# Gates and branches of a hybrid decoder's last stage as Strassen products of half blocks

**Trace summary.** One profiled execution on the slowest core, in us unless ns is written; L12 is line 12 of the kernel. 1 busy time (PEld: TensorE's weight loads), 2 busy tenths in 40 slices (PEclk: granted clock), 3 DMA queues, 4 the chain that ended last, 5 costly groups with the idle time before them and its releaser, 6 DMA issues. The chain is left out here.

```text
span 2133.9 us, 37578 instructions
## 1 busy us (share of the span) xinstructions
PE 2027.9 (95%) x16009; PEld 1369.6 (64%) x16009; DVE 871.0 (41%) x2209; ACT 577.6 (27%) x1477; POOL 133.0 (6%) x148
## 2 busy tenths in 40 slices
PE   8899999999999999999999998598889999999998
PEld 5566767676766667566777766455766666666543
DVE  4546464655646463115566666244220100010012
ACT  3323232332423232004444454232520000000000
POOL 1001010010101010000000000122310000000000
PEclk9999999999999999999999999799989999999999
DMA  4101011111101020320000000886954121110021
GB/s 143 40 22 42 21 43 30 43 31 32 51 22 42 2 92 10 109 72 21 11 11 11 1 11 1 292 319 247 377 192 153 46 54 38 34 34 0 0 79 54
DMA packets 121743, 151.20 MB, mean 71 GB/s; under 512 B 27971, under 2 KB 105195, under 8 KB 113052
## 3 DMA queue, kind: packets, MB, share of 16 engines
q1 hardware_dynamic: 110724, 76.78, 12.6%
q0 software_dynamic: 10864, 72.16, 9.2%
HBM read 136.83 MB, written 16.26 MB: 72 GB/s over the span
## 5 line engine op out<-in xcount | busy, mean ns | idle before, releaser
L870 PE MATMUL g_ps<-hT,W 128*128 128x352 f32 x1440 | 492.7, 470 | 0.2
L870 PEld LDWEIGHTS g_ps<-hT,W 128*128 128x128 f32 x1440 | 250.3, 191 | 100.3 <-ACT g_zh L723 4.0
L2665 DVE SCALAR_TENSOR_TENSOR m_sg<-m_sg,m_ps 128x352 f32<-128x352 f32 x48 | 25.0, 522 | 360.4 <-PE m_ps L2605 360.4
L1678 PE MATMUL p_ps<-hT,Wpair 128*128 128x352 f32 x384 | 128.2, 462 | 1.3 <-DMA Wpair<-in_w_in_dram 0.7
L2631 ACT ACTIVATE m_sg<-m_ps 128x352 f32<-128x352 f32 x48 | 22.3, 464 | 386.7 <-PE m_ps L2598 386.7
L2617 PE MATMUL m_ps<-m_Wo,m_mixed 128*128 128x512 f32 (+1 forms) x288 | 124.0, 592 | 1.4 <-DVE m_mixed L2668 1.4
L2598 PE MATMUL m_ps<-hT,Wgates 128*128 128x352 f32 x384 | 117.2, 464 | 1.5 <-DVEq L2654 1.5
L2598 PE MATMUL m_ps<-hT,m_Wgates 128*128 128x352 f32 x384 | 115.6, 459 | 0.0
L2598 PEld LDWEIGHTS m_ps<-hT,Wgates 128*128 128x128 f32 x384 | 73.7, 192 | 42.8 <-DVEq L2654 1.7
L2598 PEld LDWEIGHTS m_ps<-hT,m_Wgates 128*128 128x128 f32 x384 | 73.0, 190 | 40.6
L2617 PEld LDWEIGHTS m_ps<-m_Wo,m_mixed 128*128 128x128 f32 (+1 forms) x288 | 52.0, 181 | 73.1 <-issue 73.1
(11 more groups left out here) (422 smaller groups left out, 3334.5 us busy)
## 6 DMA issues: line engine op xcount, KB each, us to landing
W<-in_w_in_dram SPq DMA_DIRECT2D x32, 512.0 KB, 3.8
n_x<-in_x_prompt_dram SPq DMA_DIRECT2D x8, 512.0 KB, 7.5
g_S<-in_state_gdn_dram SPq DMA_DIRECT2D x8, 512.0 KB, 5.2
out_dram<-g_S POOLq DMA_DIRECT2D x8, 512.0 KB, 3.8
Wpair<-in_w_in_dram SPq DMA_DIRECT2D x16, 256.0 KB, 3.7
Wgates<-in_w_in_dram SPq DMA_DIRECT2D x8, 512.0 KB, 5.0
m_Wgates<-in_w_in_dram SPq DMA_DIRECT2D x8, 512.0 KB, 4.5
m_Wo<-in_w_out_dram SPq DMA_DIRECT2D x1, 4096.0 KB, 15.1
```

The lines of the kernel that those rows point to most:

```text
L870: ins = pe.matmul(ps[:, k.bank, 0:w], W[:, c_, kt, :], hT[:, kt, t0:t0 + w], start=kt == 0, stop=kt == KT - 1)
L1678: ins = pe.matmul(ps[:, fill_bank(n), 0:w], W[:, "qz".index(x), kt, :], hT[:, kt, t0:t0 + w], start=kt == 0, stop=kt == KT - 1)
L2665: v.scalar_tensor_tensor(ts[x], ts[x], 1.0, ps[:, k.bank, 0:w], ALU.add, ALU.mult).then_inc(b_emptied, 1)
```

**Old kernel.**

| | us |
|---|---|
| median of 3 runs | 2142.03 |
| their range | 2138.86 to 2146.52 |
| span of the profiled execution, first to last instruction | 2133.9 |
| PE busy in that span | 2027.9 (95%) |
| stage_merge up to `mixed`, first matmul to the first of the output projection | 1602.51 to 2003.39 |
| output projection | 2003.39 to 2127.36 |

**Computes.**

```python
gate_a, gate_b = jnp.split(jax.nn.sigmoid(merge), 2, axis=-1)      # merge = h @ w_in[:, 5928:7976]
mixed = (gate_a * jnp.einsum('bte,ed->btd', o_a, w_branch_a)       # o_a: 1024 wide
         + gate_b * jnp.einsum('bte,ed->btd', o_b, w_branch_b))    # o_b: 512 wide
x_new = x + jnp.einsum('btd,de->bte', mixed, w_out)
y = rmsnorm(x_new, final_gain)
```

**Change tried.** The eight column blocks of thirds become 16 pairs (MERGE_PAIRS), in three phases: four pairs for branch A, four for branch B, eight for the gates. A pair is a 2 x 2 block product: two column blocks of outputs (for branches 2m and 2m + 1; for the gates gate A and gate B of one block) by two halves of 528 tokens, and the depth is halved too. Strassen's algorithm in Winograd's form makes the four output blocks from seven products, of sums and differences of blocks, in place of eight. A product is two accumulation groups of 264 tokens (QUARTER) in two banks side by side; four such double banks go around.

- PE multiplies 7 products x 2 quarters x 4 matmuls (2 for branch B) in a pair, and waits for the sums where a product needs them.
- POOL makes the four weight sums S1 to S4 of each pair (128 x 512 elements each, 256 for branch B), and the activation sums of h and of o_b (th_ready, tb_ready; 128 x 2112 and 128 x 1056 elements each).
- DVE makes the activation sums of o_a at the stage's start (ta_ready), four pieces of 1056 elements and two of 2112, and combines the products: seven additions of 528 elements in a pair. In the gates' phase it also does the mix of each block one pair late (two 528-wide and one 1056-wide multiplication, one 1056-wide addition).
- ACT copies the first product out of PSUM, and does the four tanhs of a gate pair in SBUF.
- SP loads a pair's weights (load_merge_pair) into slots of WS0 or WS1 once the pair two before has been multiplied: two DMAs of 512 KB, or four of 128 KB for branch B. In stage_sample it now loads pair 0 alone (1 MB). w_out comes in three pieces after pair 9's weights, into space that earlier phases are done with (oBT, TA and a tile of its own); the x tiles come into WS0 while the last pair runs.
- The output projection does seven of the eight depth tiles of its first two halves before it waits for the last block of `mixed`; after that it is as before.

```diff
+MERGE_PAIRS = [("a", m) for m in range(KT // 2)] + [("b", m) for m in range(KT // 2)] + [("g", j) for j in range(KT)]
+HALF, QUARTER = T // 2, T // 4
+def load_merge_pair(sp, W, weights, p, loaded):
...
+    if x == "b":
+        for n in range(2):
+            for gr in range(2):
+                sp.dma_start(slots[gr * DN:(gr + 1) * DN, n * PAIRS:(n + 1) * PAIRS, :],
+                             rows[gr][:, :, (2 * m + n) * P:(2 * m + n + 1) * P]).then_inc(loaded, 16)
+        return
+    for n in range(2):
+        src, col = (w_a, (2 * m + n) * P) if x == "a" else (w_in, C_M + n * D + m * P)
+        sp.dma_start(W[:, 2 * n:2 * n + 2, :, :].rearrange("p s k n -> p (s k) n"),
+                     src.rearrange("(k p) n -> p k n", p=P)[:, :, col:col + P]).then_inc(loaded, 16)
...
         @block.sync
+            load_merge_pair(sp, W[1], weights, 1, w_loaded[1])
+            for p in range(2, NP):
+                sp.wait_ge(filled, 7 * (p - 1))
+                load_merge_pair(sp, W[p % 2], weights, p, w_loaded[p % 2])
+                if p == FIRST_G + 1:
+                    sp.dma_start(early, wo_rows[:, 0:4, :]).then_inc(wo_loaded, 16)
+                    sp.dma_start(late, wo_rows[:, 4:7, :]).then_inc(wo_loaded, 16)
+                    sp.dma_start(Wo7[:], wo_rows[:, 7, :]).then_inc(wo_loaded, 16)
+            sp.wait_ge(filled, 7 * (NP - 1))
...
         @block.tensor
+                def product(k, slot, src):
+                    free(7 * p + k - 4)
+                    bank = banks(p, k)
+                    for q in range(2):
+                        for kt in range(n):
+                            ins = pe.matmul(bank[:, q, :], A[:, slot, kt, :], src[:, kt, q * QUARTER:(q + 1) * QUARTER],
+                                            start=kt == 0, stop=kt == n - 1)
+                        if q == 0 and k == 1 and x == "a":
+                            pe.wait_ge(ta_ready, 4)
+                    ins.then_inc(filled, 1)
+                if p:
+                    pe.wait_ge(w_loaded[p % 2], merge_loads(p))
+                product(0, A11, b11)
+                pe.wait_ge(s_ready, 4 * p + 2)
+                pe.wait_ge(t_ready, 2)
+                product(1, S2, t2)
+                product(2, A12, b21)
+                pe.wait_ge(s_ready, 4 * p + 3)
+                pe.wait_ge(t_ready, 5 if x == "a" else 3)
+                product(3, S3, t3)
+                product(4, S1, t1)
+                pe.wait_ge(t_ready, 6 if x == "a" else 4)
+                product(5, A22, t4)
+                pe.wait_ge(s_ready, 4 * p + 4)
+                product(6, S4, b22)
...
         @block.scalar
+                act.wait_ge(filled, 7 * p + 1)
+                act.copy(c21, banks(p, 0)).then_inc(act_read, 1)
+                if p >= FIRST_G:
+                    act.wait_ge(dve_read, 7 * p + 2)
+                    act.activation(c11, c11, ACT.Tanh, scale=0.5).then_inc(tanhs, 1)
...
         @block.gpsimd
+            def sums(p):
+                A = slots(p)
+                if p:
+                    gp.wait_ge(w_loaded[p % 2], merge_loads(p))
+                gp.tensor_tensor(A[:, S1], A[:, A21], A[:, A22], ALU.add).then_inc(s_ready, 1)
+                gp.wait_ge(s_ready, 4 * p + 1)
+                gp.tensor_tensor(A[:, S2], A[:, S1], A[:, A11], ALU.subtract).then_inc(s_ready, 1)
+                gp.tensor_tensor(A[:, S3], A[:, A11], A[:, A21], ALU.subtract).then_inc(s_ready, 1)
+                gp.wait_ge(s_ready, 4 * p + 2)
+                gp.tensor_tensor(A[:, S4], A[:, A12], A[:, S2], ALU.subtract).then_inc(s_ready, 1)
+            sums(0)
+            sums(1)
+            (two of the four sums of h, sums(2), the other two, sums(3), sums(4), the four of o_b)
+            for p in range(5, NP):
+                sums(p)
...
         @block.vector
+            for q in range(2):
+                n = slice(q * QUARTER, (q + 1) * QUARTER)
+                v.tensor_tensor(t1[:, :, n], b12[:, :, n], b11[:, :, n], ALU.subtract).then_inc(ta_ready, 1)
+                v.wait_ge(ta_ready, 2 * q + 1)
+                v.tensor_tensor(t2[:, :, n], b22[:, :, n], t1[:, :, n], ALU.subtract).then_inc(ta_ready, 1)
+            v.tensor_tensor(b12, b22, b12, ALU.subtract).then_inc(ta_ready, 1)
...
+                for k, to, of in ((1, c12, c21), (2, c11, c21), (3, c21, c12), (4, c22, c21), (4, c12, c12),
+                                  (5, c21, c21), (6, c12, c12)):
...
+                    v.tensor_tensor(to, banks(p, k), of, ALU.add).then_inc(dve_read, 1)
+                    if p == 0 and k == 1:
+                        v.wait_ge(ta_ready, 4)
+                        v.tensor_tensor(t4, b21, t2, ALU.subtract).then_inc(ta_ready, 1)
```

More of the change, by code:

```diff
@@ new lines, in dve_reads, with banks, pieces, targets @@
+        def dve_reads(i):
+            p, k = divmod(i, 7)
+            return 7 * p + k + (k >= 4)
+        def banks(p, k):
+            n = 2 * ((7 * p + k) % 4)
+            return ps[:, n:n + 2, 0:QUARTER]
+        def pieces(ap):
+            return ap.rearrange("p (q n) -> p q n", q=2)
+        def targets(p):
+            x, m = MERGE_PAIRS[p]
+            if x == "g":
+                at = [GT[:, n, :] for n in (2, 3, p % 2, 4)]
+            else:
+                to = mixed if x == "a" else oAT
+                at = [to[:, 2 * m + n, c * HALF:(c + 1) * HALF] for n in range(2) for c in range(2)]
+            return [pieces(ap) for ap in at]
@@ L2569, in _ @@
[L2569 to L2575, removed]
+            wo_rows = w_out[0].rearrange("(k p) n -> p k n", p=P)
+            for p in range(2, NP):
[5 more added lines that the diff above has]
+                    sp.dma_start(Wo7[:], wo_rows[:, 7, :]).then_inc(wo_loaded, 16)
@@ L2588, in _ @@
         def _(pe):
[L2589 to L2607, removed]
@@ L2608, in _, with free @@
-            pe.wait_ge(wo_loaded, 16)
-            pe.wait_ge(mixes, TURNS * NU + 2)
-            for t in range(TT):
-                r = rows(t)
[L2612 to L2618, removed]
-                    ins.then_inc(o_filled, 1)
+            def free(i):
+                if i >= 0 and i % 7 == 0:
+                    pe.wait_ge(act_read, i // 7 + 1)
+                elif i >= 0:
+                    pe.wait_ge(dve_read, dve_reads(i))
@@ new lines, in _ @@
+            for p in range(NP):
+                x, n = MERGE_PAIRS[p][0], depth(p)
+                A = slots(p)
+                b11, _, b21, b22, t1, t2, t4 = sources(x)
+                t3 = sources(x)[1]
+                t_ready = {"a": ta_ready, "b": tb_ready, "g": th_ready}[x]
+                def product(k, slot, src):
[23 more added lines that the diff above has]
+                product(6, S4, b22)
@@ new lines, in project @@
+            def project(n, k0, k1):
+                t, h = divmod(n, 2)
+                r = rows(t)
+                for kt in range(k0, k1):
+                    ins = pe.matmul(ps[0:r, n % 8, :], mixed[:, kt, t * P:t * P + r], Wo[kt][:, h * 512:(h + 1) * 512],
+                                    start=kt == 0, stop=kt == KT - 1)
+                if k1 == KT:
+                    ins.then_inc(o_filled, 1)
+            pe.wait_ge(wo_loaded, 48)
+            pe.wait_ge(dve_read, 7 * (NP - 1) + 3)
@@ L2621, in _, with gate @@
+            pe.wait_ge(mixes, KT - 1)
+            for n in range(2):
+                project(n, 0, KT - 1)
+            pe.wait_ge(mixes, KT)
+            for n in range(2):
+                project(n, KT - 1, KT)
+            for n in range(2, 2 * TT):
+                if n >= 8:
+                    pe.wait_ge(summed, n - 7)
+                project(n, 0, KT)
         @block.scalar
         def _(act):
[L2623 to L2632, removed]
+            def gate(p):
+                c11, c12, c21, c22 = targets(p)
+                for k, ap in ((4, c22), (6, c21), (7, c12)):
+                    act.wait_ge(dve_read, 7 * p + k)
+                    act.activation(ap, ap, ACT.Tanh, scale=0.5).then_inc(tanhs, 1)
@@ L2633, in _ @@
+            for p in range(NP):
+                c11, c12, c21, c22 = targets(p)
+                if p > FIRST_G:
+                    gate(p - 1)
+                act.wait_ge(filled, 7 * p + 1)
[3 more added lines that the diff above has]
+                    act.activation(c11, c11, ACT.Tanh, scale=0.5).then_inc(tanhs, 1)
+            gate(NP - 1)
             for t in range(TT):
@@ L2653, in _ @@
         def _(v):
[L2654 to L2669, removed]
+            b11, b12, b21, b22, t1, t2, t4 = sources("a")
@@ new lines, in _, with mix @@
+            for q in range(2):
[4 more added lines that the diff above has]
+            v.tensor_tensor(b12, b22, b12, ALU.subtract).then_inc(ta_ready, 1)
+            def mix(j):
+                p = FIRST_G + j
+                a, b = mixed[:, j, :], oAT[:, j, :]
+                v.wait_ge(tanhs, 4 * j + 4)
+                for c in range(2):
+                    part = b[:, c * HALF:(c + 1) * HALF]
```

(8 more changed lines are left out.)

118 lines of the change are left out of this document (81 added, 37 removed).

**After the run.** Change in run time: -2.3%.

The kernel after the change takes 2091.51 us (median of 4 runs, 2089.73 to 2096.05). The kernel before, run beside it, takes 2144.2 (4 runs, 2138.86 to 2146.52). The ratio is 0.9765, 95% interval 0.9745 to 0.9786: faster by 46 to 55 us. The forecast was 2092.4, in a range of 2084 to 2108; as a change it was -49.6 us, and the two medians here differ by 52.7.

A forecast was written before the change was run, and what follows sets the result against it. The prediction took PE's matmul records, their number times their pace, to bound stage_merge. Its terms, -48.7 + 0 + 0 + 2 + 0 - 1.4 - 1.5 = -49.6 us, took 2142.0 to 2092.4 us, range 2084 to 2108.

The forecast's parts named there:

- Part 1: PE's matmul records in stage_merge: 1568 of 264 columns at 222.6 ns replace 1344 at 295.9 ns, -48.7 us.
- Rival (d): Matmul time in stage_merge does not fall because 224 more records eat it, needing 253.6 ns a record; 2%.
- Part 2: DVE's and ACT's additions, mix, copy and tanhs in stage_merge stay covered by PE's products: 0 us.
- rival (b): DVE and POOL exclude each other and DVE goes first at the stage's start: 7 us instead of 2, 2097; 10%.
- Part 3: POOL's weight and activation sums in stage_merge, taken at 2.5 ns a column, stay hidden: 0 after the start.
- the free limit of 5.1: POOL's price in ns a column up to which 15,600 columns are ready for pair 3's second product after 80 us.
- Rival (a): POOL's price decides: gain gone at 8.3 ns a column, about 2240 us at 12 ns; 4%.
- Part 4: Start of stage_merge: PE waits for first sums as DVE and POOL take turns, +2 us, bounds 0 to 7.
- Part 5: SP's weight loads for each pair in stage_merge arrive in time, branch B with 3 us of slack: 0 us.
- rival (c): Branch B's loads come 6 us later, PE waits 3 us in each of pairs 5 to 7: 2101; 6%.
- Part 6: Change to the output projection: its early records cover the last addition, tanh and mix, -1.4 us.
- Part 7: stage_sample: 0.75 MB less of merge weights shares the DMA engines with the gathers, -1.5 us, bounds 0 and 4.4.

The follow-up runs named there:

- eight-product kernel: Kernel after the change, but with eight plain half-block products and no sums in place of seven products: 2140.89 us, ratio to before 0.9982.
- three times the price: Kernel after the change, with POOL's sums issued again so that its work is tripled: 2147.99 us, ratio to before 1.0032.
- Early sums: Kernel after the change, with POOL making pair 0's four weight sums at the end of stage_sample: 2086.54 to 2097.44 us, ratio to before 0.9773.
- DVE first: Kernel after the change, with POOL's first sums waiting until DVE's five activation pieces are done: 2093.33 us in one run.
- second trace of the kernel before: The kernel before, run again without an edit to see how far two traces lie apart: 2145.6 us.
- doubled kernel: Kernel after the change, with POOL's sums issued again so that its work is doubled: 2093.16 us, ratio to before 0.9772.

**Why the prediction was right, step by step.**

The forecast came out 0.9 us from the median, and that closeness is luck: the change was -52.7 us by the medians against -49.6, and the median of the kernel before is 2144.2 here, where the forecast started from 2142.0. The mechanism and its main term are not luck, as the parts show.

**Part 1** carried it, and held to 0.1 ns: 222.67 ns a record against 222.6. 1568 x 222.67 = 349.1 us against 397.7 is -48.6, and the eight-product kernel shows that the number of records makes the gain. Rival (d) needed 253.6 ns. Two neighbouring rows of 256 and 352 columns were enough to price a shape that the trace did not have.

**Part 2** held: 706 ns for the addition (0.71), 705, 1251 and 1258 ns in the mix, and no wait of PE on DVE or ACT but the one at the start. That the mix would meet POOL's sums, as rival (b) has it, did not come about: no piece of the mix is longer than 710, 1253 or 1260 ns, because POOL's sums of the next weights begin only behind it (the first two mixes end at 1789.05 and 1813.97, and POOL begins at 1789.53 and 1814.52, when the weights have landed).

**Part 3** held in the value, 2.12 ns a column against the 2.5 taken, and on the side that matters: 4.2 ns is still hidden, and the free limit of 5.1 lies between that and 6.4, as the runs have it. Its rows gave only 0.93 and 179 ns as neighbours, so the 2.5 was a choice and not a bound. The Trainium skill, "GPSIMD Engine Reference", section 3.1 Elementwise, from which 2.2 ns was estimated, agrees with this trace to 4%. Rival (a) was priced too kindly, though: it has the gain gone at 8.3 ns, and it was gone at three times 2.12 = 6.4. By its formula three times the price is (6.4 - 5.1) x 15.6 = 20 us late at pair 3's second product; the trace has 8.04 + 9.95 + 17.06 = 35.05 up to there. The first step that it left out is the fixed share of every piece: the 14 pieces of 512 columns and four of 2112 that lie ahead take 3 x (14 x 1.27 + 4 x 4.66) = 109 us one by one, 29 more than the 80 allowed, against 20 by columns alone. In the trace they take 119.4, from 1612.44 to 1731.89: the turns with DVE stretch the first six from 7.6 to 13.6 us, and each dependent piece starts some 0.07 us late. That is 39 us late, of which PE lost about 4 at the lower clock behind the first two gaps and waited 35. Then the formula stops at that deadline, where the trace has 11.26 us more at o_b's sums and the clock's loss behind each gap. The forecast did not hang on it.

**Part 4**: the turns were right, the 2 us were 0.94 us. Early sums take the gap away, DVE first makes it 3.66. The loss at the low clock stayed: the first 24 records took 8.03 us, 5.34 at full pace, so 1.75 beside the gap (1.83 predicted). That this loss was the same in both kernels is in part luck: in the second trace of the kernel before it was 12.67 - 9.47 = 3.20, and in the doubled kernel 6.63 - 3.56 = 3.07. The turns are what the Trainium skill, "SBUF — State Buffer", section Who interferes with whom, describes, an exclusive lock on the port pair that the two engines share; this trace agrees, with one end every 1.12 us, and shows besides that here neither engine kept the other out for longer than one piece.

**Part 5** held with more room than reckoned. In the trace of the kernel after, SP's four DMAs for a branch B pair and POOL's first two sums (11.1 us reckoned to the end of S2, 14.3 free):

```profile
1709.07 2.57 SPq L2513 DMA_DIRECT2D m_WS<-in_w_branch_b_dram  x4
...
1714.05 0.73 POOL L2744 TENSOR_TENSOR m_WS<-m_WS 128x256 f32<-128x256 f32 x1 [9.59 <-DMA m_WS<-in_w_branch_b_dram]
...
1714.86 0.73 POOL L2746 TENSOR_TENSOR m_WS<-m_WS 128x256 f32<-128x256 f32 x1
```

S2 is there 6.5 us after the trigger, and rival (c) found no place.

**Part 6** held: no step of another engine ahead of the projection now, against 1.4 us before. In the kernel after the last mix ends at 1963.5 (5.6 us were reckoned for it; it is 5.3 after the last product):

```profile
1962.23 1.26 DVE L2802 TENSOR_TENSOR m_mixed<-m_mixed,oAT 128x1056 f32<-128x1056 f32 x1
```

**Part 7** was mis-sized. The step "0.75 MB less is 0.75 / 0.407 = 1.8 us of DMA time ... I take -1.5" booked the freed DMA time as time of the path. The wait went from 3.31 us to 3.10 and the stretch lost 0.2 us; in the second trace of the kernel before, with all the bytes, the wait was 3.02 and the stretch 41.9, so the 1.5 us is not there. The stretch itself spreads by 5 us among kernels that load the same, so a small cost of the bytes is neither shown nor ruled out. The wait is named DMA; what makes it as long as it is was not tried.

The terms that are seen in this stage, parts 1, 4 and 6, came to -48.1 predicted and -49.04 measured (-50.4 against the second trace of the kernel before); the sum with part 7 was -49.6. Beyond that the medians carry a spread of some us that no step of the change explains.

**What to carry to other kernels.**

Where the chain is an unbroken line of matmul records, a change is worth the records that it takes away times their pace, and that pace is read from the rows of the next smaller and larger shape. Work moved to helper engines costs nothing up to a price that can be worked out, but count the fixed share of every piece, write down every deadline on the way, not only the tightest, and add to each missed one what PE loses behind it at the lower clock. Bytes taken off a busy queue are not microseconds taken off the path: ask which wait they end, and how far that wait spreads without any change.

**What was not expected of the hardware.**

- Most gaps in PE's work cost more than themselves: 1.7 us more behind the one of 2.5 us (clock 0.50 over the first 2 us), 2.7 more behind that of 3.66 (0.50 over the first 2 us, 0.65 over the next 5), and 2.0 more behind that of 5.38 (0.56 over the first 3.95 us). Behind the gap of 0.94 us the clock was 1.00 over the first 2 us.
- DVE and POOL share out the start piece by piece, and the profile writes the blocked half into the duration: 2.2 us for a piece of 1.26 us on its own. DVE's additions with one operand in PSUM take no part in this: 706 ns on average once, and 706 with POOL's work tripled.
- Two executions of one unchanged kernel can reach the same instruction 8.6 us apart (1602.51 and 1611.08) and then agree to 0.01 us over each steady group of records.
